# The gate product of an expert stage: one fp32 product against two fp32r products

## The chip, the cores and the metric

The kernel runs on one core of one Trainium2 chip. The metric is device time in microseconds (us). TensorE (PE in the rows) multiplies, VectorE (DVE), ScalarE (ACT) and GpSimd (POOL) work on tiles of 128 partitions, and SyncE (SP) issues the transfers. PEld is TensorE's weight load, which has a row of its own beside PE.

## The reference

It is a decoder trunk of two layers with 256 tokens and a width of 1024. Each layer ends with a retrieval over 128 x 128 single-neuron experts. For every token and each of 8 heads, 16 experts are chosen by two keys, and:

```
g   = softmax(sc)                                   # 16 chosen scores of a head
act = gelu(einsum('bchkd,bcd->bchk', u[eidx], h))
out = einsum('bchk,bchkd->bcd', g * act, v[eidx])   # eidx = i1 * 128 + i2
```

All inputs are float32.

## The kernel before

**The whole.** The two layers are one loop, so each edit acts twice. A layer has a mixer (input projections, three branches, output), then the choice of the experts, then the expert stage, in which the edit lies. The order on each engine is written out by hand, with semaphores between engines.

**The expert stage.** It doesn't gather. It multiplies all 16384 experts densely and weights them by a gate matrix. Expert rows come in 128 pieces of u and 128 of v, each 128 x 1024 floats (512 KB), in a ring of four. SyncE issues the load of piece m when TensorE is done with unit m-4. ScalarE rounds the piece to fp32r (`x_hi`, line 1411). POOL (for u) or VectorE (for v) subtracts that from the piece (`x_lo`, line 1416). TensorE multiplies the u piece with the tokens in 24 fp32r products of 256 columns (`u_unit`, `three_passes`, lines 360 to 362). ScalarE takes the result through GELU.

**The gate matrix.** For a token s, its 128 choices (8 heads x 16) each have a first key, a second key and a weight. They lie as columns of `choice` [128 choices, 3, 256 tokens]. The matrix of token s is the product of two one-hot matrices over the choices, the first scaled by the weights. Tokens go in 64 groups of four (`GB = 4`). For group g:

- VectorE compares a row of 0..127 with the keys and writes both one-hots of the four tokens into buffer g % 3 of `hots` (line 1828, 128 x 1024). It waits for the gate block g-3, which read that buffer.
- POOL scales the first one-hot of three tokens (line 1742), ScalarE that of the fourth (line 1699), each when VectorE is done.
- TensorE multiplies (line 1638), four fp32 products of 128 x 128 into one bank of three, and the trace shows eight matmuls and eight weight loads for it. I call this the gate block g.
- VectorE multiplies part of the activations with the result (line 1836), ScalarE copies the rest (line 1704), both in step g+3.

**The order.** The first 66 u units (`EARLY`) run before the first block. Then blocks 0 to 57 each are followed by unit 66+g (`MIXED = 58`), blocks 58 to 63 follow one another, then come the last four units, and then the v products (line 1657). On ScalarE step g is: `x_hi(66 + g)`, its part of scaling, the copy of the gates of g-3, and in every second step a GELU. On POOL step g is `x_lo(66 + g)` and then its scaling.

Of the kernel before, what the change touches and what calls it, by code (L numbers as in the profile page):

```python
# [22 lines left out]
ALU = mybir.AluOpType  # L23
ACT = mybir.ActivationFunctionType
F32 = mybir.dt.float32
# [5 lines left out]
P = 128  # L31
# [67 lines left out]
XR = 4  # L99
EARLY = 66  # L100
GB = 4
EXPERT_SMALL = 4 * (2 * XR * D + 2 * 512 + 2 * 2 * GB * P + 3 * S)


def constants():
# [46 lines left out]
def trunk(nc, x_in, pos_tok, pos_row, const, wstream, small, rows, ffn_row, subkeys, xstream, out):  # L152
    V, A, PE, PO = nc.vector, nc.scalar, nc.tensor, nc.gpsimd
    with ExitStack() as ctx:
# [72 lines left out]
        s_xu, s_uev, s_gated = sem("expert_unit_multiplied"), sem("expert_gelu"), sem("expert_gated")  # L227
        s_hot, s_wp, s_wa = sem("one_hots"), sem("one_hots_weighted_pool"), sem("one_hots_weighted_act")
        s_gates = sem("gates_spread")
        s_gev_v, s_gev_a = sem("gates_taken_dve"), sem("gates_taken_act")  # L230
        s_phi, s_plo, s_xffn = sem("probs_hi"), sem("probs_lo"), sem("x_ffn")
        s_store = sem("stored")
# [67 lines left out]
        with nc.Fori(0, L) as layer:  # L300
# [1218 lines left out]
            with ExitStack() as tmp:  # L1519
                sb("expert_pieces", [P, 2 * XR * D], F32, tmp)  # L1520
                pair_at = nc.sbuf_base
                sb("third_hot", [P, 2, 2, S], F32, tmp)
                p_hi = nc.alloc_sbuf_tensor_at("p_hi", [P, 2, 2, S], F32R, offset=pair_at)
                hot = sb("hot", [P, 2, 2, GB, P], F32, tmp)
                choice = sb("choice", [P, 3, S], F32, tmp)
                acts_at = nc.sbuf_base
                assert acts_at + 4 * EARLY * S == late_at
                acts = sb("acts", [P, NKEY, S], F32, tmp)
# [32 lines left out]
                MIXED = NKEY - EARLY - AFTER  # L1561
                LATE_FROM = LATE_PAIRS - AFTER // 2

                hot3 = nc.alloc_sbuf_tensor_at("hot3", [P, 2, GB, P], F32, offset=pair_at)

                def hots(g):

                    return (hot[:, 0], hot[:, 1], hot3[:])[g % 3]

                def gelu_step(q):  # L1570

# [25 lines left out]
                with nc.Block(no_gpsimd_drain=True) as block:  # L1597
# [5 lines left out]
                    @block.tensor  # L1603
                    def _(pe):
                        def u_unit(m):

                            b = ubank(m)[:, (m % 2) * S:(m % 2 + 1) * S]
                            r = m // 2 - UBANKS
                            if r >= 0 and m % 2 == 0:
                                pe.wait_ge(s_uev, r + 1)  # L1610
                                if r >= EARLY // 2:
                                    pe.wait_ge(s_gated, r - EARLY // 2 + 1)
                            pe.wait_ge(s_xlo_pool, m + 1)
                            w = [a[:, m % XR].rearrange("p (k c) -> p k c", k=KT) for a in (xr_hi, xr_lo)]
                            for k in range(KT):
                                mm = three_passes(b, [a[:, k, :] for a in w], [a[:, k, :] for a in feat],
                                                  k == 0, k == KT - 1)
                            mm.then_inc(s_xu, 1)

                        for m in range(EARLY):  # L1620
                            u_unit(m)
                            if m == EARLY - 5:

                                pe.wait_ge(s_chosen, 1)
                                for t in range(NT):
                                    for j in range(3):
                                        tr = PE.transpose(bank[t][:, j * P:(j + 1) * P], sel[:, t, j, :], ident)
                                    tr.then_inc(s_gt, 1)
                        for g in range(GT):
                            if g >= GBANKS:  # L1630
                                pe.wait_ge(s_gev_a, g - GBANKS + 1)
                                pe.wait_ge(s_gev_v, g - GBANKS + 1)
                            else:
                                pe.wait_ge(s_gttk, NT)
                            pe.wait_ge(s_wp, g + 1)
                            pe.wait_ge(s_wa, g + 1)
                            for j in range(GB):
                                mm = PE.matmul(bank[g % GBANKS][:, j * P:(j + 1) * P], hots(g)[:, 0, j, :], hots(g)[:, 1, j, :],  # L1638
                                               start=True, stop=True)
                            mm.then_inc(s_gates, 1)  # L1640
                            if g < MIXED:
                                u_unit(EARLY + g)
                        for m in range(EARLY + MIXED, NKEY):
                            u_unit(m)

                        pe.wait_ge(s_gev_v, GT)
                        pe.wait_ge(s_gev_a, GT)
                        for i in range(NKEY):
                            pe.wait_ge(s_plo, i // 2 + 1)
                            pe.wait_ge(s_xlo_dve, i + 1)  # L1650
                            m = VU + i
                            for t in range(NT):
                                ph = p_hi[:, pslot(i // 2), i % 2, t * P:(t + 1) * P]
                                pl = acts_lo[i // QUARTER][:, i % QUARTER, t * P:(t + 1) * P]
                                for p, w, first, last in ((ph, xr_hi, True, False), (ph, xr_lo, False, False), (pl, xr_hi, False, True)):
                                    for h in range(2):
                                        mm = PE.matmul(bank[2 * t + h][:], p, w[:, m % XR, h * 512:(h + 1) * 512],  # L1657
                                                       start=first and i == 0, stop=last and i == NKEY - 1)
                            mm.then_inc(s_xu, 1)

                    @block.scalar
                    def _(act):
# [27 lines left out]
                        for g in range(GT + LAG):  # L1690
                            if EARLY + g < NKEY:
                                x_hi(act, EARLY + g)
                            if g == 0:
                                act.wait_ge(s_gttk, NT)
                            if g < GT:

                                act.wait_ge(s_hot, g + 1)
                                h1, s = hots(g)[:, 0, GB - 1, :], GB * g + GB - 1
                                A.activation(h1, h1, ACT.Copy, scale=choice[:, 2, s:s + 1]).then_inc(s_wa, 1)
                            if g >= LAG:  # L1700

                                act.wait_ge(s_gev_v, g - LAG + 1)
                                a, b = spread(g - LAG, slice(EARLY + 2 * multiplied(g - LAG), NKEY))
                                A.activation(a, b, ACT.Copy).then_inc(s_gev_a, 1)
                            for q in range(LATE_FROM):
                                if gelu_step(q) == g:
                                    late_activations(q)
# [22 lines left out]
                    @block.gpsimd  # L1730
                    def _(pool):
                        for m in range(XR - 1, EARLY):
                            x_lo(pool, m)
                        for g in range(GT):
                            if EARLY + g < NKEY:
                                x_lo(pool, EARLY + g)
                            if g == 0:
                                pool.wait_ge(s_gttk, NT)

                            pool.wait_ge(s_hot, g + 1)  # L1740
                            h1, n = hots(g)[:, 0, 0:GB - 1, :], GB - 1
                            PO.tensor_tensor(h1, h1, over(choice[:, 2, GB * g:GB * g + n], P), ALU.mult).then_inc(s_wp, 1)

                    @block.vector
                    def _(dve):
# [77 lines left out]

                        for g in range(GT + LAG):
                            if g < GT:
                                if g >= 3:
                                    dve.wait_ge(s_gates, g - 2)
                                V.tensor_tensor(hots(g), iota.unsqueeze(1).unsqueeze(1).to_broadcast([P, 2, GB, NKEY]),  # L1828
                                                choice[:, 0:2, GB * g:GB * (g + 1)].unsqueeze(3).to_broadcast([P, 2, GB, NKEY]),
                                                ALU.is_equal).then_inc(s_hot, 1)  # L1830
                            if g >= LAG:

                                dve.wait_ge(s_gates, g - LAG + 1)
                                dve.wait_ge(s_uev, EARLY // 2 + multiplied(g - LAG))
                                a, b = spread(g - LAG, slice(0, EARLY + 2 * multiplied(g - LAG)))
                                V.tensor_tensor(a, a, b, ALU.mult).then_inc(s_gev_v, 1)
                            for q in range(LATE_FROM):
                                if gelu_step(q) + 1 == g:
                                    gated(q)
# [133 lines left out]
```

## Time and profile before

| what | us |
|---|---|
| median of 3 runs (lowest to highest) | 2935.26 (2932.39 to 2936.99) |
| the profiled execution | 2939.03 |
| its span | 2937.3 |
| TensorE busy in it | 2654.2 (90%) |
| VectorE, ScalarE, POOL busy | 1679.8, 1265.1, 986.3 |

The span reaches from the first to the last instruction in the profile. The ends of matmuls are modelled, so their starts are read and not their durations. A row of the timeline gives the start, the duration, engine, line and operation, what is written and read, and in brackets the idle time before it with what ended it.

### The profile page before, as it was taken

The numbers are of one execution on the slowest core, as the hardware profiler recorded it, in microseconds if no ns is written. First come the engines' busy times: TensorE is split into PE (matmuls) and PEld (weight loads), VectorE is DVE, ScalarE is ACT, GpSimd is POOL, SyncE is SP. The second block draws the span as 40 slices with busy tenths as digits, with TensorE's granted clock in tenths as the row PEclk, the third lists the DMA queues.
The fourth block names the chain that finished last, engine by engine and source line by source line (L and its number), as shares of the span: only waits on it lengthen the run. The fifth ranks groups of instructions, "written<-read, shape, count | busy, mean of one in ns | idle before, by whom it ended". The sixth has DMA issues, their size and how long they took to land. (4 is left out here: it accounts for less than half of the span.)

```text
span 2937.3 us, 45445 instructions
## 1 busy us (share of the span) xinstructions
PE 2654.2 (90%) x18238; PEld 2421.5 (82%) x18238; DVE 1679.8 (57%) x2523; ACT 1265.1 (43%) x1874; POOL 986.3 (34%) x476
## 2 busy tenths in 40 slices
PE   6988979689979999999979888877999799999998
PEld 5976768689979998888778777677999799978887
DVE  4881247639964454555558622575399645555554
ACT  3453344234435444444434443532344354444443
POOL 0004434008868880000000053340188688700000
PEclk9999989889989999999979988898999899999999
DMA  4433202325534435555554332033355344355554
GB/s 171 172 129 115 101 15 102 138 99 177 183 129 142 139 123 170 194 192 193 168 179 157 130 115 86 15 115 137 108 180 187 112 141 144 120 177 194 192 192 165
DMA packets 95080, 418.40 MB, mean 142 GB/s; under 512 B 10640, under 2 KB 11024, under 8 KB 77456
## 3 DMA queue, kind: packets, MB, share of 16 engines
q1 hardware_dynamic: 94864, 415.42, 41.7%
q8 instruction: 148, 2.42, 0.3%
q14 instruction: 68, 0.56, 0.1%
HBM read 414.33 MB, written 1.05 MB: 141 GB/s over the span
## 5 line engine op out<-in xcount | busy, mean ns | idle before, releaser
L1411 ACT ACTIVATE xr_hi<-xr 128x1024 fp32r<-128x1024 f32 x512 | 541.9, 1060 | 805.5 <-DMA xr<-in_xstream 804.7
L1416 POOL TENSOR_TENSOR xr_lo<-xr,xr_hi 128x1024 fp32r<-128x1024 f32 x256 | 631.3, 2472 | 427.1 <-ACT xr_hi L1411 426.5
L360 PE MATMUL bank<-featH,xr_hi 128*128 128x256 f32 x2048 | 592.5, 289 | 10.9 <-POOL xr_lo L1416 10.9
L361 PE MATMUL bank<-featL,xr_hi 128*128 128x256 f32 x2048 | 580.5, 283 | 0.0
L362 PE MATMUL bank<-featH,xr_lo 128*128 128x256 f32 x2048 | 580.1, 283 | 0.0
L1416 DVE TENSOR_TENSOR xr_lo<-xr,xr_hi 128x1024 fp32r<-128x1024 f32 x256 | 313.7, 1225 | 326.8 <-ACT xr_hi L1411 326.7
L349 POOL TENSOR_TENSOR ring_lo<-ring,ring_hi 128x2048 fp32r<-128x2048 f32 x36 | 168.7, 4687 | 905.8 <-ACT ring_hi L334 905.8
L360 PE MATMUL bank<-featH,ring_hi 128*128 128x256 f32 x1344 | 396.8, 295 | 31.3 <-PEq L742 19.9
L360 PEld LDWEIGHTS bank<-featH,xr_hi 128*128 128x128 f32 x2048 | 392.0, 191 | 12.8 <-POOL xr_lo L1416 11.3
L361 PEld LDWEIGHTS bank<-featL,xr_hi 128*128 128x128 f32 x2048 | 391.8, 191 | 0.0
L362 PEld LDWEIGHTS bank<-featH,xr_lo 128*128 128x128 f32 x2048 | 391.3, 191 | 0.0
L361 PE MATMUL bank<-featL,ring_hi 128*128 128x256 f32 x1344 | 385.1, 287 | 0.0
L362 PE MATMUL bank<-featH,ring_lo 128*128 128x256 f32 x1344 | 384.4, 286 | 0.0
L1657 PE MATMUL bank<-xr_hi,p_hi 128*128 128x512 f32 x1024 | 317.4, 391 | 7.7 <-DVE acts_lo L1846 7.7
L334 ACT ACTIVATE ring_hi<-ring 128x2048 fp32r<-128x2048 f32 x124 | 236.5, 1909 | 187.7 <-PE bank L362 127.7
L1657 PE MATMUL bank<-xr_lo,p_hi 128*128 128x512 f32 x1024 | 316.8, 391 | 0.0
L1657 PE MATMUL bank<-xr_hi,acts_lo 128*128 128x512 f32 x1024 | 316.5, 391 | 0.0
L1828 DVE TENSOR_TENSOR hot<-bank,choice 128x1024 f32<-128x1024 f32 x128 | 156.3, 1224 | 249.6 <-PE bank L1638 249.5
L360 PEld LDWEIGHTS bank<-featH,ring_hi 128*128 128x128 f32 x1344 | 262.0, 195 | 41.8 <-issue 36.6
L361 PEld LDWEIGHTS bank<-featL,ring_hi 128*128 128x128 f32 x1344 | 261.7, 195 | 4.4 <-issue 4.4
L362 PEld LDWEIGHTS bank<-featH,ring_lo 128*128 128x128 f32 x1344 | 261.2, 194 | 0.0
L349 DVE TENSOR_TENSOR ring_lo<-ring,ring_hi 128x2048 fp32r<-128x2048 f32 x88 | 209.1, 2378 | 88.1 <-ACT ring_hi L334 87.2
(317 smaller groups left out, 4270.6 us busy)
## 6 DMA issues: line engine op xcount, KB each, us to landing
xr<-in_xstream SPq DMA_DIRECT2D x512, 512.0 KB, 3.3
ring<-in_wstream SPq DMA_DIRECT2D x132, 1024.0 KB, 4.8
smw<-in_small SPq DMA_DIRECT2D x2, 1238.0 KB, 7.9
subk<-in_subkeys SPq DMA_DIRECT2D x2, 1024.0 KB, 6.5
x<-in_x SPq DMA_DIRECT2D x1, 1024.0 KB, 7.7
g_row<-in_ffn_row SPq DMA_DIRECT2D x2, 512.0 KB, 4.3
out<-x SPq DMA_DIRECT2D x1, 1024.0 KB, 4.7
cst<-in_const SPq DMA_DIRECT2D x1, 432.0 KB, 3.1
```

Of the source, the lines that this page charges most:

```text
L334: A.activation(ring_hi[:, nth(u) % HIS], ring[:, u % RING], ACT.Copy).then_inc(s_hi, 1)
L349: (PO if on_pool(u) else V).tensor_tensor(ring_lo[:, u % RING], ring[:, u % RING], ring_hi[:, nth(u) % HIS].bitcast(F32), ALU.subtract).th ...
L360: PE.matmul(o, s_hi_lo[0], m_hi_lo[0], start=first, stop=False)
L361: PE.matmul(o, s_hi_lo[0], m_hi_lo[1], start=False, stop=False)
L362: return PE.matmul(o, s_hi_lo[1], m_hi_lo[0], start=False, stop=last)
L1411: A.activation(xr_hi[:, m % XR], xr[:, m % XR], ACT.Copy).then_inc(s_xhi, 1)
L1416: (PO if m < NKEY else V).tensor_tensor(xr_lo[:, m % XR], xr[:, m % XR], xr_hi[:, m % XR].bitcast(F32), ALU.subtract).then_inc(s_xlo_pool ...
L1657: mm = PE.matmul(bank[2 * t + h][:], p, w[:, m % XR, h * 512:(h + 1) * 512], start=first and i == 0, stop=last and i == NKEY - 1)
L1828: V.tensor_tensor(hots(g), iota.unsqueeze(1).unsqueeze(1).to_broadcast([P, 2, GB, NKEY]), choice[:, 0:2, GB * g:GB * (g + 1)].unsqueeze(3) ...
```

## The change

The weight of the choices is split into a high half (rounded to fp32r, `gate_hi`) and the rest. The first one-hot is scaled by each: ScalarE writes the high product of all four tokens into a third part of the buffer, then POOL multiplies the one-hot in place with the low half, for all four tokens and after ScalarE. TensorE adds both products, low and high, in PSUM. The one-hots become fp32r. The buffers of `hots` go from three to two, so VectorE's comparison waits for block g-2 and ScalarE waits for it as well. The high half is made once per layer, by ScalarE (a copy of 128 x 256) and the low half by POOL (a subtraction of 128 x 256), both inside step 0 and ahead of its scaling.

```diff
-EXPERT_SMALL = 4 * (2 * XR * D + 2 * 512 + 2 * 2 * GB * P + 3 * S)
+EXPERT_SMALL = 4 * (2 * XR * D + 2 * 3 * GB * P + 4 * S)
...
-                hot = sb("hot", [P, 2, 2, GB, P], F32, tmp)
+                hot = sb("hot", [P, 2, 3, GB, P], F32R, tmp)
+                gate_hi = sb("gate_hi", [P, S], F32R, tmp)
...
-                    return (hot[:, 0], hot[:, 1], hot3[:])[g % 3]
+                    return hot[:, g % 2]
...
                             for j in range(GB):
-                                mm = PE.matmul(bank[g % GBANKS][:, j * P:(j + 1) * P], hots(g)[:, 0, j, :], hots(g)[:, 1, j, :],
-                                               start=True, stop=True)
+                                for part in (2, 0):
+                                    mm = PE.matmul(bank[g % GBANKS][:, j * P:(j + 1) * P], hots(g)[:, part, j, :], hots(g)[:, 1, j, :],
+                                                   start=(part == 2), stop=(part == 0))
...
                             if g == 0:
                                 act.wait_ge(s_gttk, NT)
+                                A.activation(gate_hi[:], choice[:, 2, :], ACT.Copy).then_inc(s_ghi, 1)
+                                act.wait_ge(s_ghi, 1)
                             if g < GT:
                                 act.wait_ge(s_hot, g + 1)
-                                h1, s = hots(g)[:, 0, GB - 1, :], GB * g + GB - 1
-                                A.activation(h1, h1, ACT.Copy, scale=choice[:, 2, s:s + 1]).then_inc(s_wa, 1)
+                                if g >= 2:
+                                    act.wait_ge(s_gates, g - 1)
+                                for j in range(GB):
+                                    n = GB * g + j
+                                    w = A.activation(hots(g)[:, 2, j, :], hots(g)[:, 0, j, :].bitcast(F32), ACT.Copy,
+                                                     scale=gate_hi[:, n:n + 1].bitcast(F32))
+                                w.then_inc(s_wa, 1)
...
                             if g == 0:
-                                pool.wait_ge(s_gttk, NT)
-
-                            pool.wait_ge(s_hot, g + 1)
-                            h1, n = hots(g)[:, 0, 0:GB - 1, :], GB - 1
-                            PO.tensor_tensor(h1, h1, over(choice[:, 2, GB * g:GB * g + n], P), ALU.mult).then_inc(s_wp, 1)
+                                pool.wait_ge(s_ghi, 1)
+                                PO.tensor_tensor(choice[:, 2, :], choice[:, 2, :], gate_hi[:].bitcast(F32), ALU.subtract).then_inc(s_glo, 1)
+                                pool.wait_ge(s_glo, 1)
+
+                            pool.wait_ge(s_wa, g + 1)
+                            h1 = hots(g)[:, 0]
+                            PO.tensor_tensor(h1, h1.bitcast(F32), over(choice[:, 2, GB * g:GB * (g + 1)], P), ALU.mult).then_inc(s_wp, 1)
...
-                                if g >= 3:
-                                    dve.wait_ge(s_gates, g - 2)
-                                V.tensor_tensor(hots(g), iota.unsqueeze(1).unsqueeze(1).to_broadcast([P, 2, GB, NKEY]),
+                                if g >= 2:
+                                    dve.wait_ge(s_gates, g - 1)
+                                V.tensor_tensor(hots(g)[:, 0:2], iota.unsqueeze(1).unsqueeze(1).to_broadcast([P, 2, GB, NKEY]),
```

## Rows read from the trace of the kernel before

**Rows 1.** The page: busy time by engine, and the chain that ended last.

```profile
PE 2654.2 (90%) x18238; PEld 2421.5 (82%) x18238; DVE 1679.8 (57%) x2523; ACT 1265.1 (43%) x1874; POOL 986.3 (34%) x476
...
PE 20%; DVE 7%; issue 1%; POOL 0%; DMA 0%; ACT 0%; SPq 0%; DVEq 0%; POOLq 0%; ACTq 0%
```

**Rows 2.** Table by stretches: us, then busy time per engine, PEclk, DMA share, GB/s.

```profile
1000.00:1080.00 80.00, 80.00 (x688) 80.00 (x687) 41.59 (x53) 38.49 (x87) 68.97 (x45) 1.00 0.42 139
...
1090.00:1100.00 10.00, 6.51 (x33) 6.38 (x34) 4.81 (x7) 3.42 (x11) 5.50 (x6) 0.66 0.01 2
```

**Rows 3.** Timeline of TensorE, one group of the middle.

```profile
1000.57 1.05 PE L1638 MATMUL bank<-hot 128*128 128x128 f32 x8
...
1001.58 0.28 PE L361 MATMUL bank<-featL,xr_hi 128*128 128x256 f32 x1
...
1004.30 1.05 PE L1638 MATMUL bank<-hot 128*128 128x128 f32 x8
```

**Rows 4.** Timeline of TensorE, first fp32r products with 64 columns.

```profile
52.26 0.19 PE L360 MATMUL bank<-ring_hi,featH 128*128 128x64 f32 x1
...
52.29 0.27 PE L361 MATMUL bank<-ring_lo,featH 128*128 128x64 f32 x1
...
52.40 0.28 PE L362 MATMUL bank<-ring_hi,featL 128*128 128x64 f32 x1
```

**Rows 5.** Timeline of VectorE, the comparison that follows the block at 1000.57.

```profile
1001.66 1.22 DVE L1828 TENSOR_TENSOR hot<-bank,choice 128x1024 f32<-128x1024 f32 x1 [2.04 <-PE bank L1638]
```

**Rows 6.** Timeline of ScalarE, one step of the middle.

```profile
1004.04 1.06 ACT L1411 ACTIVATE xr_hi<-xr 128x1024 fp32r<-128x1024 f32 x1 [1.53 <-DMA xr<-in_xstream]
1005.00 0.39 ACT L1699 ACTIVATE hot<-hot,choice 128x128 f32<-128x128 f32 x1
1005.30 0.24 ACT L1704 ACTIVATE acts<-bank 128x112 f32<-128x112 f32 x1
```

**Rows 7.** Timeline of POOL in the middle.

```profile
1004.31 0.86 POOL L1742 TENSOR_TENSOR hot<-hot,choice 128x384 f32<-128x384 f32 x1
1005.18 2.41 POOL L1416 TENSOR_TENSOR xr_lo<-xr,xr_hi 128x1024 fp32r<-128x1024 f32 x1
1007.54 0.83 POOL L1742 TENSOR_TENSOR hot<-hot,choice 128x384 f32<-128x384 f32 x1
```

**Rows 8.** Timeline of the beginning, POOL, TensorE and ScalarE.

```profile
867.43 0.82 POOL L1742 TENSOR_TENSOR hot<-hot,choice 128x384 f32<-128x384 f32 x1
868.21 2.35 POOL L1416 TENSOR_TENSOR xr_lo<-xr,xr_hi 128x1024 fp32r<-128x1024 f32 x1
...
868.35 2.05 PE L1638 MATMUL bank<-hot 128*128 128x128 f32 x8 [4.89 <-POOL hot L1742]
...
872.03 0.38 ACT L1704 ACTIVATE acts<-bank 128x248 f32<-128x248 f32 x1
```

**Rows 9.** Timeline of the end in layer one, blocks 58 to 63 and what follows.

```profile
1086.38 1.06 ACT L1411 ACTIVATE xr_hi<-xr 128x1024 fp32r<-128x1024 f32 x1 [0.99 <-DMA xr<-in_xstream]
...
1086.51 1.05 PE L1638 MATMUL bank<-hot 128*128 128x128 f32 x8
...
1091.05 1.13 PE L1638 MATMUL bank<-hot 128*128 128x128 f32 x8 [1.97 <-POOL hot L1742]
...
1091.23 2.35 POOL L1416 TENSOR_TENSOR xr_lo<-xr,xr_hi 128x1024 fp32r<-128x1024 f32 x1 [0.44 <-ACT xr_hi L1411]
...
1094.62 5.46 PE L1638 MATMUL bank<-hot 128*128 128x128 f32 x24 [2.45 <-POOL hot L1742]
...
1099.74 0.49 PE L360 MATMUL bank<-featH,xr_hi 128*128 128x256 f32 x1
```

**Rows 10.** Timeline of TensorE, the same end in layer two.

```profile
2557.45 4.57 PE L1638 MATMUL bank<-hot 128*128 128x128 f32 x24 [1.98 <-POOL hot L1742]
...
2561.77 0.36 PE L360 MATMUL bank<-featH,xr_hi 128*128 128x256 f32 x1
```

**Rows 11.** The line that issues the expert loads, 1000 to 1020 us.

```profile
DMA to landing us min/median/max: 3.1/3.2/4.2
```

More of the change, by code:

```diff
@@ L229, in trunk @@
         s_gates = sem("gates_spread")
+        s_ghi, s_glo = sem("gate_weights_hi"), sem("gate_weights_lo")
         s_gev_v, s_gev_a = sem("gates_taken_dve"), sem("gates_taken_act")
@@ L1521, in trunk @@
                 pair_at = nc.sbuf_base
-                sb("third_hot", [P, 2, 2, S], F32, tmp)
+                hot = sb("hot", [P, 2, 3, GB, P], F32R, tmp)
                 p_hi = nc.alloc_sbuf_tensor_at("p_hi", [P, 2, 2, S], F32R, offset=pair_at)
-                hot = sb("hot", [P, 2, 2, GB, P], F32, tmp)
                 choice = sb("choice", [P, 3, S], F32, tmp)
+                gate_hi = sb("gate_hi", [P, S], F32R, tmp)
                 acts_at = nc.sbuf_base
@@ L1562, in trunk @@
                 LATE_FROM = LATE_PAIRS - AFTER // 2
-                hot3 = nc.alloc_sbuf_tensor_at("hot3", [P, 2, GB, P], F32, offset=pair_at)
                 def hots(g):
-                    return (hot[:, 0], hot[:, 1], hot3[:])[g % 3]
+                    return hot[:, g % 2]
                 def gelu_step(q):
```

## The prediction

> **What bounds the kernel now.** I first read the busy shares and the chain of waits. TensorE is busy for 90% of the span, and the chain that ended last runs mostly through it [rows 1]. The edited lines lie in the stretch in which the gate product of group g alternates with the u unit of expert row 66+g, 57 times after the first (g = 1 to 57), in each of the two layers. So next I read the table by stretches there. From 1000 to 1080 us TensorE and its weight loads are busy all the time at a granted clock of 1.00, POOL for 86% of it, VectorE and ScalarE for about half. From 1090 to 1100, the end of that stretch, TensorE is busy 65% at a mean clock of 0.66 [rows 2]. The reader is to see two regimes: a middle in which only TensorE's own time counts, and a beginning and an end in which TensorE waits for the makers of the one-hots.
>
> The timeline of TensorE gives the middle's period. Gate products start at 1000.57 and again at 1004.30: 3.73 us [rows 3]. Between 1001.58 and 1004.30 lie 23 products of 256 columns, 2.72 / 23 = 0.118 us each, so the unit's 24 take 2.84. The gate block (8 instructions, two for each of four fp32 products) costs 3.73 - 2.84 = 0.89 us, 0.111 us an instruction.
>
> **The change part by part.**
>
> *TensorE.* Four fp32 products of two instructions each become eight fp32r products of one. The number of weight loads and matmuls, eight each, stays. What does an fp32r product with 128 columns cost? No row before has it. From above the nearest is the 256-column one, 0.118. From below it is the 64-column one of a projection unit [rows 4]. Its first product starts at 52.26, the second at 52.29, the third at 52.40, and the later ones keep the last distance. So the columns stream in 0.03 us (64 columns at 2.4 GHz in one pass is 0.027), and after the first each has to wait 0.11 us all the same. What it waits for is its own load of 128 columns of weights. A 128-column stream of 0.053 us would hide behind that load as the 64-column one does. I take 0.111, which makes 8 x 0.111 = 0.89 us a block: the same as now. Over 2 x 58 groups that with units gives 0. The bound above is 8 x (0.118 - 0.111) x 116 = +6.5 us. Downward the weight loads exclude a gain, unless they too get quicker (a rival, below).
>
> The Trainium skill has a rule that speaks for the change (FP8 and Floating Point Precision, TensorE Precision Notes): true FP32 takes four passes through the array, reduced precision one. By it two passes of four go, half of the block, 0.45 us a group; by the row nothing goes, since the loads, not the passes, pace the block.
>
> *VectorE.* The comparison that writes the one-hots keeps its 1024 elements, 1.22 us. Only two buffers are left instead of three. So the comparison of group g now waits for gate block g-2, not g-3. A comparison starts 1.66 - 0.57 = 1.09 us after the start of the block that frees it [rows 5].
>
> *ScalarE.* One scaled copy of 128 elements becomes four. A copy comes 0.30 us before the next instruction and lasts 0.39 [rows 6], so four take 3 x 0.30 + 0.39 = 1.29, and +0.90 us a group. ScalarE's sum for a group in the middle is then 0.96 for the split of the expert weights, 1.20, 0.15 and 0.3 to 0.8 for GELU and the taken gates: at most 3.1 of 3.73.
>
> *POOL.* The multiplication grows from 384 to 512 elements. It held POOL for 5.18 - 4.31 = 0.87 us [rows 7], or 0.78 in the first group [rows 8]. I take 1.10 (1.04 to 1.16), +0.27. The subtraction of one expert row holds it for 7.54 - 5.18 = 2.36. Sum 3.46 us of 3.73: 93%, still under TensorE's period. Also it must now come after ScalarE's four copies, where the two ran side by side.
>
> *Does the middle still hide the longer chain?* Count from the end of unit 62+g, which issues the load of row 66+g. That lands 3.1 to 4.2 us after its issue, 3.2 in the median [rows 11], is split by 4.5 and subtracted by POOL by 7.0. The comparison of group g waits for block g-2, which starts at 3.73, so it runs from 4.8 to 6.1; ScalarE's copies to 7.4; POOL's multiplication to 8.5. Block g is due at 3 x 3.73 = 11.2. So 2.7 us of slack are left, and the landing scatters by only 1. What lies behind the waiting ScalarE is the next weight split (not due before 8.2), behind the waiting POOL the next subtraction, done at 10.9 and needed at 15.8. The middle costs 0. Were the cover gone, a group could not be quicker than POOL's 3.46, so even then nothing is lost.
>
> *Beginning.* TensorE stands 4.89 us before block 0, until POOL's first multiplication, 867.43 + 0.82 [rows 8]. POOL gains ahead of that a subtraction of 256 elements with a link (0.55 + 0.1, from 2.36 us for 1024), and the longer multiplication (+0.27). ScalarE's copy of 256 elements is bounded by 0.38 for 248; that and its four copies end at about 866.8, behind POOL's own subtraction, so they are hidden. +0.95 us a layer, 1.9 in all.
>
> *End.* Groups 58 to 63 have no unit behind their block, so no unit hides the makers. Before, blocks 58, 60 and 61 start at 1086.51, 1091.05 and 1094.62, the last three blocks run back to back, and the remaining units start at 1099.74 [rows 9]. Blocks 60 and 61 wait for POOL, whose 126th and 127th subtractions sit ahead of the multiplications. After: ScalarE reaches split 126 at 1087.2 and not 1086.38 (behind the four copies of group 59, which end at 1086.4, and a GELU). POOL subtracts to 1090.6 and multiplies to 1091.7; block 60 at 1091.9 (+0.8). POOL goes on with 127 to 1094.05 and multiplies to 1095.15; block 61 at 1095.35 (+0.7). From there two buffers rule: from a block's start to the start of the block two later it is 1.09 + 1.22 + 1.29 + 1.10 and about 0.25 of handing over = 4.95 us, and a half clock adds 0.9 to 1.0 to it. Block 62 then starts at 1096.9, block 63 at 1095.35 + 4.95 = 1100.3, or 1101.3 if block 61 runs at the half clock. It ends 0.9 or 1.7 later. The units start at 1101.2 to 1103.0: +1.5 to +3.3. In the second layer block 61 starts at 2557.45 and the units at 2561.77 [rows 10]; the same sum gives 2564.0 to 2565.8: +2.2 to +4.0. TensorE idles more than before here, and its clock was down already, so I take values near the upper ends, 3.0 + 3.5 = 6.5 us. Everything after is queued behind these units (loads 128 and on, the last GELUs, the v products), so the delay stays.
>
> *Sum.* 0 + 0 + 1.9 + 6.5 = +8.4 us. The profiled execution took 2939.0 us (span 2937.3), so 2947.4 by its own account. It lies 3.8 above the median of the runs, 2935.26, so I forecast **2943.7**. Bounds of this case: ends 1.9 + 3.7 = +5.6 below, 1.9 + 7.3 + 2 (units that start at the half clock) + 6.5 (wider products) = +17.7 above.
>
> **The rivals.**
>
> *A. The product gets quicker after all (faster).* The mechanism is a weight load that costs fp32r products of 128 columns less than 0.11. Then the block could fall to 8 x 0.053 = 0.43, the period to 3.27, and POOL's 3.46 becomes the bound: (3.73 - 3.46) x 114 = -31 us, with +8.4 at the ends -22: 2913. It decides from 0.102 us a product downward, where 8 x 0.009 x 116 = 8.4. Against it: the loads of one-pass products in rows 4 show no such thing at the same 128 x 128 weights.
>
> The Trainium skill (TensorE: Matmul & The Clock Gate, Back-to-back issue gap) gives about 81 ns for a sustained load and product at 128 columns. By that estimate the block takes 0.65, -0.24 a group, -28 in all, and 2916 with the ends.
>
> *B. A narrow fp32r product costs more than a wide one.* If below 256 columns it took four passes, 128 columns would stream 0.213 us: (8 x 0.213 - 0.89) x 116 = +94, 3038 or more with the ends. The spacing of 0.11 at 64 columns would fit that too (four passes are 0.107); the 0.03 between the first two starts does not.
>
> *C. The ends hide it.* The clock stays up, the second buffer is free sooner, or POOL's waits shrink: +1 to +5, 2936 to 2940. For it: in the second layer the last blocks ran quicker than in the first.
>
> *D. POOL becomes the bound.* It needs a multiplication over 1.37 us. At 1.45, which the 384-element rows make unlikely, it would be 0.08 x 114 = +9 more: 2953.
>
> **How the numbers follow.** No change to be told is within 0.2%, 5.9 us. Forecast 0.60, A 0.10, B 0.03, C 0.22, D 0.05. The forecast's case is slower nearly throughout (0.57 of 0.60), B and D are slower: 0.65. C and the forecast's low edge are the same: 0.25. Faster 0.10. The range leaves out A, B and the outer part of D: 2936 to 2952.
>
> **What would show it.** Right: 8 gate matmuls a group about 0.11 apart, a period of 3.73 in the middle; POOL busy 93% there; four copies at 0.30 on ScalarE; block 0 about 1 us later against the last early unit; about 2.5 us between blocks 61 and 63 each, and 2 to 4 us from block 58 to the remaining units more than before. Wrong: any period but 3.73 in the middle, above all one of 3.46, or ends that keep their 13.2 us from block 58 to the units.

## The result

The changed kernel is slower. Its median over 20 runs is 2947.84 us, against 2936.15 for the kernel before over 20 runs beside it: the ratio is 1.0038, 95% interval [1.0028, 1.0048], or +11.2 us (8 to 14). One of the changed kernel's 20 runs took 8016.86 us, nothing shows why, and the ratio leaves it out. The forecast was +8.4. The profiled execution took 2947.55 us with a span of 2945.8, against 2939.03 and 2937.3: +8.5.

**The middle.** The timeline of TensorE in the changed kernel, first and last period between blocks 1 and 58 of layer one, against [rows 3]:

```profile
875.21 1.00 PE L1638 MATMUL bank<-hot 128*128 128x128 f32 x8
...
878.94 1.00 PE L1638 MATMUL bank<-hot 128*128 128x128 f32 x8
...
1084.28 1.00 PE L1638 MATMUL bank<-hot 128*128 128x128 f32 x8
...
1088.01 1.00 PE L1638 MATMUL bank<-hot 128*128 128x128 f32 x8
```

57 periods take 1088.01 - 875.21 = 212.80 us, 3.733 each. Before it was 212.97, 3.736. The product is split differently, and a group gains only 0.003 us.

The starts inside a block show what has changed and what has not. These are the first three starts of a block, in the kernel before and in the changed one (rows of TensorE say f32 for fp32r too, and a row's count is of the matmuls that a narrow window caught):

```profile
1000.57 0.27 PE L1638 MATMUL bank<-hot 128*128 128x128 f32 x1
1000.68 0.39 PE L1638 MATMUL bank<-hot 128*128 128x128 f32 x2
1000.79 0.39 PE L1638 MATMUL bank<-hot 128*128 128x128 f32 x2
```

```profile
1002.14 0.22 PE L1638 MATMUL bank<-hot 128*128 128x128 f32 x1
1002.20 0.39 PE L1638 MATMUL bank<-hot 128*128 128x128 f32 x2
1002.32 0.39 PE L1638 MATMUL bank<-hot 128*128 128x128 f32 x2
```

Before, the second matmul starts 0.11 us after the first, and so does each later one. After, the second starts 0.06 after the first, so the product itself has become shorter. But the third starts 0.12 after the second, and the later ones 0.11 apart: they wait for something that did not get shorter.

The table by stretches of the changed kernel (columns as in [rows 2]), the same 80 us:

```profile
1000.00:1080.00 80.00, 80.00 (x688) 80.00 (x687) 42.31 (x55) 57.21 (x150) 74.12 (x44) 1.00 0.44 144
```

TensorE runs as many instructions as before. ScalarE went from 38.5 to 57.2 us of 80, POOL from 69.0 to 74.1 (93%), and neither shows in the time.

**The makers.** The timeline of POOL in the changed kernel's middle, against [rows 7], and the lines on the one-hots from the list by tile (minimum, median and maximum in ns):

```profile
1003.06 1.06 POOL L1751 TENSOR_TENSOR hot<-hot,choice 128x512 fp32r<-128x512 f32 x1
1004.06 2.41 POOL L1417 TENSOR_TENSOR xr_lo<-xr,xr_hi 128x1024 fp32r<-128x1024 f32 x1
```

```profile
L1704 ACT ACTIVATE hot<-hot,gate_hi x512: 383/391/408, 865.6 to 2564.7; 128x128 fp32r<-128x128 f32 x171
L1837 DVE TENSOR_TENSOR hot<-bank,choice x128: 1216/1225/1226, 852.4 to 2562.5; 128x1024 fp32r<-128x1024 f32 x128
L1751 POOL TENSOR_TENSOR hot<-hot,choice x128: 1032/1040/1077, 868.5 to 2565.1; 128x512 fp32r<-128x512 f32 x128
```

POOL's multiplication holds it for 1.00 us, the lower side of what was taken. The comparison keeps 1.225.

**The beginning.** The timeline of the changed kernel from the last early unit to block 0, ScalarE, POOL and TensorE, against [rows 8]:

```profile
865.21 0.41 ACT L1695 ACTIVATE gate_hi<-choice 128x256 fp32r<-128x256 f32 x1
...
867.69 0.72 POOL L1746 TENSOR_TENSOR choice<-choice,gate_hi 128x256 f32<-128x256 f32 x1
868.49 1.04 POOL L1751 TENSOR_TENSOR hot<-hot,choice 128x512 fp32r<-128x512 f32 x1
...
869.63 1.94 PE L1638 MATMUL bank<-hot 128*128 128x128 f32 x8 [5.90 <-POOL hot L1751]
```

POOL starts the multiplication 0.80 us after the start of its new subtraction. TensorE waits 5.90 us and not 4.89.

**The end.** The timeline of TensorE from block 58 to the first v product, layer one, against [rows 9]:

```profile
1088.01 1.00 PE L1638 MATMUL bank<-hot 128*128 128x128 f32 x8
1089.24 1.08 PE L1638 MATMUL bank<-hot 128*128 128x128 f32 x8 [0.22 <-POOL hot L1751]
1093.15 1.94 PE L1638 MATMUL bank<-hot 128*128 128x128 f32 x8 [2.83 <-DVE acts L1845]
...
1096.46 1.94 PE L1638 MATMUL bank<-hot 128*128 128x128 f32 x8 [1.38 <-POOL hot L1751]
1099.04 1.94 PE L1638 MATMUL bank<-hot 128*128 128x128 f32 x8 [0.64 <-POOL hot L1751]
1102.35 1.94 PE L1638 MATMUL bank<-hot 128*128 128x128 f32 x8 [1.38 <-POOL hot L1751]
1104.09 0.52 PE L361 MATMUL bank<-featH,xr_hi 128*128 128x256 f32 x1
...
1121.66 0.71 PE L1657 MATMUL bank<-xr_hi,p_hi 128*128 128x512 f32 x2 [3.81 <-DVE acts_lo L1855]
```

The last blocks no longer run back to back, each waits for its makers. From block 61 to block 63 it is 5.89 us, from block 60 to 62 also 5.89. The reader is to see the chain itself in the other engines' timelines, here the makers of group 63:

```profile
1098.44 1.23 DVE L1837 TENSOR_TENSOR hot<-bank,choice 128x1024 fp32r<-128x1024 f32 x1 [0.96 <-PE bank L1638]
...
1099.70 1.28 ACT L1704 ACTIVATE hot<-hot,gate_hi 128x128 fp32r<-128x128 f32 x4 [1.96 <-DVE hot L1837]
...
1101.06 1.04 POOL L1751 TENSOR_TENSOR hot<-hot,choice 128x512 fp32r<-128x512 f32 x1 [2.27 <-ACT hot L1704]
```

The row of block 60 (1093.15) names VectorE, whose work on the bank ended last. POOL's multiplication for that block starts at 1091.86, 1.29 ahead of it, the same distance as for block 63, so POOL alone would have held it as long.

Block 61 starts at 1096.46. The comparison of group 63 starts 1.98 later (the block at the half clock), the four copies 1.26 after that, the multiplication 1.36 after that and block 63 1.29 after that.

**The units behind the end**, which the prediction had only at the edge of its range. The table by stretches from the first of the four last units to the last, of the kernel before and of the changed kernel, layer one:

```profile
1099.70:1111.50 11.80, 11.77 (x98) 11.56 (x97) 3.57 (x4) 2.79 (x4) 0.00 (x0) 0.99 0.40 133
```

```profile
1104.10:1117.80 13.70, 13.70 (x97) 13.55 (x97) 3.55 (x4) 2.79 (x4) 0.00 (x0) 0.82 0.34 113
```

The same instructions take 1.9 us longer at a mean clock of 0.82 and not 0.99.

**Where the time went**, from the starts of blocks, units and v products in both traces (us, after minus before):

| stretch | layer 1 | layer 2 |
|---|---|---|
| wait ahead of block 0 | +1.01 | +1.02 |
| block 0 to block 1 | +0.39 | -0.62 |
| blocks 1 to 58, the middle | -0.17 | -0.19 |
| block 58 to the last four units | 16.08 - 13.23 = +2.85 | 16.15 - 12.54 = +3.61 |
| these units to the first v product | 17.57 - 15.58 = +1.99 | 17.67 - 15.44 = +2.23 |

That is 12.1 us. The spans differ by 8.5: 0.3 more was lost ahead of the first stretch, and 3.8 came back between the first v product of layer one and the last early unit of layer two. The first v products of layer one ran at a mean clock of 0.74 over their first 10 us before and 0.83 after, which is part of it. The rest isn't explained. This part of the program is the same in both kernels, and from the first v product of layer one to block 0 of layer two it took 1214.45 us before, 1211.68 after, 1215.42 with two buffers alone and 1210.92 with serial makers alone: it differs by some us from profile to profile. So it is luck that the spans differ by almost exactly the forecast +8.4. The medians of all runs differ by 11.7, closer to the 12.1.

### The profile page after: what moved, and what is told of

It is laid out like the page before. It is cut to its first block and busy times, and to the rows that moved or that the text cites. A ratio compares the mean times of both kernels' runs of the same rounds, so it can differ in the third digit from the quotient of the medians.

```text
span 2945.8 us, 45957 instructions
## 1 busy us (share of the span) xinstructions
PE 2657.4 (90%) x18238; PEld 2423.2 (82%) x18238; DVE 1677.7 (57%) x2523; ACT 1382.9 (47%) x2260; POOL 1011.3 (34%) x478
## 5 line engine op out<-in xcount | busy, mean ns | idle before, releaser
L361 PEld LDWEIGHTS bank<-featH,xr_hi 128*128 128x128 f32 x2048 | 393.0, 192 | 12.1 <-POOL xr_lo L1417 10.2
L1837 DVE TENSOR_TENSOR hot<-bank,choice 128x1024 fp32r<-128x1024 f32 x128 | 156.6, 1225 | 265.9 <-PE bank L1638 265.9
```

What stands on the lines that cost most here:

```text
L361: PE.matmul(o, s_hi_lo[0], m_hi_lo[0], start=first, stop=False)
L1837: V.tensor_tensor(hots(g)[:, 0:2], iota.unsqueeze(1).unsqueeze(1).to_broadcast([P, 2, GB, NKEY]), choice[:, 0:2, GB * g:GB * (g + 1)].unsq ...
```

## The experiments

Each ratio is to the kernel before, run beside it.

### TensorE's part alone

```diff
-                hot = sb("hot", [P, 2, 2, GB, P], F32, tmp)
+                hot = sb("hot", [P, 2, 2, GB, P], F32R, tmp)
...
-                                mm = PE.matmul(bank[g % GBANKS][:, j * P:(j + 1) * P], hots(g)[:, 0, j, :], hots(g)[:, 1, j, :],
-                                               start=True, stop=True)
+                                for part in range(2):
+                                    mm = PE.matmul(bank[g % GBANKS][:, j * P:(j + 1) * P], hots(g)[:, 0, j, :], hots(g)[:, 1, j, :],
+                                                   start=(part == 0), stop=(part == 1))
...
```

(The cuts leave out the same change of type for the third buffer and for what the scaling reads.)

> The kernel before with only TensorE's part of the change: fp32r one-hots, and the same fp32r product issued twice for each token (the gates come out doubled). Makers and three buffers as before. Theory, each product is paced by its own weight load of about 0.111 us: the block stays 0.89 us, the middle's period 3.73, block 58 to the last units 13.2 us, the time within 3 us of before. Rival, the passes pace it: eight one-pass products of 128 columns take 0.43, the period falls to 3.3, the time by 50 us. Rival, narrow fp32r products take four passes: period 4.5, +94 us.

Measured: 1.0013 [1.0000, 1.0026], +4 us. Two blocks of the middle, TensorE's timeline:

```profile
1000.82 1.00 PE L1639 MATMUL bank<-hot 128*128 128x128 f32 x8
1004.55 1.00 PE L1639 MATMUL bank<-hot 128*128 128x128 f32 x8
```

3.73 us, with eight loads and eight products as before. Both rivals fall. The time came out at +4, just outside the 3 us that were expected, but its interval (0 to 8) reaches down to no change. The makers keep their work and their order, and yet the four last units run slower, here the first layer's by stretches:

```profile
1096.40:1108.90 12.50, 12.46 (x97) 12.25 (x97) 3.58 (x4) 2.79 (x5) 0.00 (x0) 0.92 0.38 125
```

The mean clock is 0.92, against 0.99 before over the same units. From the first of them to the first v product it is 16.38 us and 16.39, against 15.58 and 15.44. So in this profile the fp32r product does cost something, though not where it stands. From block 58 to the last units it is 13.44 and 13.59 us, against 13.23 and 12.54.

### One product

```diff
-                hot = sb("hot", [P, 2, 2, GB, P], F32, tmp)
+                hot = sb("hot", [P, 2, 2, GB, P], F32R, tmp)
...
```

(The cuts leave out the same as in the run above.)

> The kernel before with one fp32r product for each token in place of the fp32 one (the low half of the weights is left out): four loads and products a group. Theory: 4 x 0.111 = 0.45, period 3.29, 0.44 x 114 = -50 us, and some 3 us less at the ends, where four products at the half clock take 0.85 and not 1.7: -53 us. Rival, the passes pace it: 0.21 a block, but POOL's 3.13 to 3.2 a group becomes the bound: -62 to -68 us.

Measured: 0.9816 [0.9800, 0.9832], -54 us. The timeline of TensorE:

```profile
1003.06 0.56 PE L1638 MATMUL bank<-hot 128*128 128x128 f32 x4
1006.35 0.56 PE L1638 MATMUL bank<-hot 128*128 128x128 f32 x4
```

The 57 periods from block 1 to block 58 take 187.34 us, 3.287 each, 0.447 less for four loads and four products less: 0.112 us for a load with its product. This is the price that no row before had.

This run halves loads and products together, so by itself it doesn't say which of the two paces the block. Two rows of the kernel before do. Both are of fp32 products of 64 columns at a granted clock of 1.00. The first has weights of 15 columns, the second of 128:

```profile
256.62 1.07 PE L797 MATMUL bank<-smw,lxT 128*15 128x64 f32 x16
449.12 1.00 PE L945 MATMUL bank<-xbcT,qT 128*128 128x64 f32 x8
```

With 15 columns of weights the 16 matmuls start 0.056 us apart. With 128 they start 0.11 apart, except for the second, which comes 0.055 after the first. The moving columns are the same and each matmul has a load of its own in both rows. So what costs 0.11 is the load of 128 columns, and neither the product nor a fixed price of an instruction.

### Two buffers alone

```diff
-                    return (hot[:, 0], hot[:, 1], hot3[:])[g % 3]
+                    return hot[:, g % 2]
...
-                                if g >= 3:
-                                    dve.wait_ge(s_gates, g - 2)
+                                if g >= 2:
+                                    dve.wait_ge(s_gates, g - 1)
```

> The kernel before with two one-hot buffers in place of three, nothing else. With parallel makers two groups need 1.09 + 1.22 + 0.82 + 0.3 = 3.4 us, 1.7 a group, which is what a block at the half clock takes anyway. Theory (the end is lost only where long makers and two buffers meet): 0 to +2 us in all, block 58 to the last units 13.2 to 14. Rival, the missing buffer alone costs the end: +6 us, 16 us from block 58 to the units.

Measured: 1.0005 [0.9995, 1.0015], +1.5 us. From block 58 to the last units it is 14.55 us in layer one and 13.66 in layer two, against 13.23 and 12.54. Layer one lies above the 13.2 to 14 that were expected, and far from the rival's 16. Block 63 starts 4.47 us after block 61 in both layers (1102.29 and 1097.82 in the first), where the changed kernel takes 5.89.

### Serial makers alone

```diff
-                                h1, s = hots(g)[:, 0, GB - 1, :], GB * g + GB - 1
-                                A.activation(h1, h1, ACT.Copy, scale=choice[:, 2, s:s + 1]).then_inc(s_wa, 1)
+                                for j in range(GB):
+                                    h1, s = hots(g)[:, 0, j, :], GB * g + j
+                                    w = A.activation(h1, h1, ACT.Copy, scale=choice[:, 2, s:s + 1])
+                                w.then_inc(s_wa, 1)
...
-                            pool.wait_ge(s_hot, g + 1)
-                            h1, n = hots(g)[:, 0, 0:GB - 1, :], GB - 1
+                            pool.wait_ge(s_wa, g + 1)
+                            h1, n = hots(g)[:, 0], GB
```

> The kernel before, three buffers and fp32 products, but with ScalarE scaling all four one-hots and POOL multiplying all four again after it (the weights enter squared). Theory: start +0.27 a layer from POOL's longer multiplication; end +0.7 a layer, since the third buffer lets the makers run ahead; middle 3.73: +2 us in all. Rival, the serial chain alone costs the end: +2.8 to +3.6 a layer, +7 us in all.

Measured: 1.0009 [1.0000, 1.0019], +2.6 us. The end takes 12.66 and 13.59 us, -0.6 and +1.1, where +0.7 was expected. With a third buffer the last three blocks stay back to back:

```profile
1095.95 4.45 PE L1638 MATMUL bank<-hot 128*128 128x128 f32 x24 [1.87 <-POOL hot L1744]
```

How much such an end differs by itself can be read from the run with the early start (below), which leaves this stretch as it was before: it took 13.49 and 13.41 us there, so the kernel before's 12.54 is at the low side. Against 12.5 to 13.5, serial makers alone are no loss, two buffers alone (14.55, 13.66) are at most a small one, and TensorE's part alone (13.44, 13.59) is none. In the changed kernel and with the halves made early it takes 16.06 to 16.16 us. So no part alone makes the end of the changed kernel. Long makers on two buffers do, with two fp32r products or with one (15.83 and 15.85 in the changed kernel without its low product). No run has them with the fp32 product. The chain of makers is as long here as in the changed kernel, but it is shared over three buffers.

### The halves made early

```diff
+                            if m == EARLY - 3:
+                                act.wait_ge(s_gttk, NT)
+                                A.activation(gate_hi[:], choice[:, 2, :], ACT.Copy).then_inc(s_ghi, 1)
+                                act.wait_ge(s_ghi, 1)
                             if m == EARLY - 7:
...
+                        pool.wait_ge(s_ghi, 1)
+                        PO.tensor_tensor(choice[:, 2, :], choice[:, 2, :], gate_hi[:].bitcast(F32), ALU.subtract).then_inc(s_glo, 1)
+                        pool.wait_ge(s_glo, 1)
                         for g in range(GT):
...
```

(The same lines leave step 0 of both engines.)

> The changed kernel with the two halves of the weights made ahead of step 0, in time in which ScalarE and POOL wait. Theory: of the 1.0 us that the start lost a layer, the subtraction of 256 elements and its link are 0.65 to 0.75 and go, the longer multiplication stays: TensorE waits 5.2 us before block 0 and not 5.9, the time is about 1.4 us under the changed kernel's (+10 us against before). Rival, the start is set by ScalarE's copies and not by POOL: the wait stays 5.9.

Measured: 1.0046 [1.0029, 1.0062], +13.5 us (9 to 18), where +10 was expected. TensorE's wait ahead of block 0 is what was expected:

```profile
869.95 1.94 PE L1638 MATMUL bank<-hot 128*128 128x128 f32 x8 [5.23 <-POOL hot L1752]
876.41 1.00 PE L1638 MATMUL bank<-hot 128*128 128x128 f32 x8
```

The wait is 0.67 us shorter, so POOL's subtraction was two thirds of the start's loss. The time shows no gain, but its interval is far wider than the 1.4 us that were expected. The trace doesn't settle it either. From block 0 to block 1 it is 6.46 us here (6.53 in layer two) at a mean clock of 0.55, against 5.58 and 5.85 in the changed kernel at 0.65 and 0.62. But the same stretch took 5.20 us in layer one and 6.47 in layer two of the kernel before (0.71 and 0.54), with the same instructions, and in exchange the units before the v products took 1.0 and 1.2 us less here than in the changed kernel. What TensorE gets back from a shorter wait depends on when the clock comes back, and one profile doesn't show an average of that.

### Fewer uncovered blocks

```diff
-                AFTER = 4
+                AFTER = 2
...
                             x_hi(act, VU + q - LATE_FROM + 1)
+                        x_hi(act, VU + 2)
...
                             x_lo(dve, VU + q - LATE_FROM + 1)
+                        x_lo(dve, VU + 2)
```

> The changed kernel with two units behind the last blocks and not four (AFTER = 2): blocks 58 and 59 get a unit to hide their makers. Theory (uncovered blocks cost the chain of makers, 2.5 us each, and keep the clock down): from block 58 to the first v product some 26 to 28 us in place of 33.7, so 10 to 14 us under the changed kernel, within 4 us of before. Rival, the end is a fixed delay from the last splits and GELUs: the stretch stays over 32 us, the time within 3 us of the changed kernel's.

Measured: 1.0025 [1.0016, 1.0034], 7 us over before, so about 4 under the changed kernel and not the 10 to 14 expected. From block 58 to the first v product it is 29.3 us in both layers (1088.86 to 1118.15 in the first), in place of 33.7. The rival falls by the trace, since the stretch is under 32 us. The time alone would not have told (4 us under the changed kernel, where the rival allowed 3). The theory's 26 to 28 was too hopeful as well: four uncovered blocks still cost their chain, and the wait ahead of the v products grew from 3.8 to 4.8. The trace gives 4.4 us a layer, 8.8 in all, the time only half of that; where the rest was lost isn't explained.

### The start and both ends of the kernel before

```diff
-                            if m + XR - 1 < EARLY:
+                            if m + XR - 1 < EARLY + 1:
                                 x_hi(act, m + XR - 1)
...
+                            if m == EARLY - 3:
+                                act.wait_ge(s_gttk, NT)
+                                act.wait_ge(s_hot, 1)
+                                h1 = hots(0)[:, 0, GB - 1, :]
+                                A.activation(h1, h1, ACT.Copy, scale=choice[:, 2, GB - 1:GB]).then_inc(s_wa, 1)
...
                             PO.tensor_tensor(h1, h1, over(choice[:, 2, GB * g:GB * g + n], P), ALU.mult).then_inc(s_wp, 1)
+                            if g == 0:
+                                x_lo(pool, EARLY)
```

(With it the split of row 66 and its subtraction leave step 0.)

> The kernel before with the weight split of row 66 and the scaling of group 0 ahead of the last early unit, in time in which their engines wait. Theory (the start is only a matter of order): the 4.9 us that TensorE waits before block 0 go, and the half clock after it: -10 to -14 us in all. Rival, a load or the comparison is what block 0 really waits for: under 2 us a layer go.

Measured: 0.9953 [0.9939, 0.9968], -14 us. Block 0 now follows the last early unit with no gap:

```profile
865.43 0.28 PE L362 MATMUL bank<-featH,xr_lo 128*128 128x256 f32 x1
865.55 1.05 PE L1638 MATMUL bank<-hot 128*128 128x128 f32 x8
```

The same with AFTER = 2, edited as above:

> The kernel before with the early start of the run above and two units behind the last blocks and not four. Theory: -10 to -14 us from the start and -3 to -4 us a layer from the end, -16 to -22 us in all. Rival, both save the same idle time once: no more than the run with the start alone.

Measured: 0.9924 [0.9909, 0.9940], -22 us (median 2914.41). This version computes what the kernel before computes, and it beats both. The end gave more than expected in the trace: from block 58 to the first v product it is 22.67 and 22.59 us, against 29.24 and 29.20 with the early start alone.

### The bound that stood behind TensorE

```diff
-                                for part in (2, 0):
+                                for part in (2,):
...
-                                                   start=(part == 2), stop=(part == 0))
+                                                   start=True, stop=True)
```

> The changed kernel without its low product (makers unchanged, four loads and products a group). It tests what the prediction took for the next bound. Theory: TensorE alone would run the middle at 3.29 us, but POOL's subtraction and longer multiplication need 2.35 + 1.00 = 3.35, so POOL becomes the bound: period 3.35 to 3.40, POOL busy over 97%, 38 to 44 us under the changed kernel in the middle and some 3 at the ends: -30 to -36 us against before. Rival, POOL keeps up: 3.29, -41 us against before or more.

Measured: 0.9887 [0.9866, 0.9909], -33 us. Its table by stretches and POOL's timeline:

```profile
1000.00:1060.00 60.00, 60.00 (x503) 59.81 (x502) 34.92 (x45) 47.86 (x126) 60.00 (x36) 1.00 0.46 157
```

```profile
1000.82 2.45 POOL L1417 TENSOR_TENSOR xr_lo<-xr,xr_hi 128x1024 fp32r<-128x1024 f32 x1
1003.17 1.09 POOL L1751 TENSOR_TENSOR hot<-hot,choice 128x512 fp32r<-128x512 f32 x1
1004.17 2.45 POOL L1417 TENSOR_TENSOR xr_lo<-xr,xr_hi 128x1024 fp32r<-128x1024 f32 x1
```

POOL is busy all the time, in a period of 1004.17 - 1000.82 = 3.35 us. Had the changed kernel's product really become quicker, it would have stopped here, as the first rival said (with 3.46).

### Everything that helped

One fp32r product with both ends:

> The kernel before with one fp32r product for each token (the low half of the weights is left out), the early start of group 0 and two units behind the last blocks. Theory: the parts lie in different stretches and add: -54 from the middle, -22 from the ends, -72 to -78 us. Rival: the shorter middle brings the makers to their limit at its ends, and under -65 us is left.

Measured: 0.9754 [0.9735, 0.9774], -72 us (median 2862.92). The two parts had given -54 and -22, so within the interval (-78 to -66) they add. It leaves the low half of the weights out, so it is coarser than both kernels: it shows what the loads cost and is no replacement.

## Why the prediction was right

The direction, the place and the range held. The forecast was 3 us too low, and one term of its sum, the clock's, was put at nothing and measured over 4.

- **TensorE's block stays 0.89 us.** Period 3.733, forecast 3.73. The 64-column products of [rows 4] told the price of the load, and one product in place of two (0.112 a piece) confirmed it. The Trainium skill says that true FP32 takes four passes through the array (FP8 and Floating Point Precision, TensorE Precision Notes). The trace agrees: before, the two matmuls of a product start 0.11 apart, twice the 0.053 that 128 columns need at 2.4 GHz, and the first fp32r product is followed after 0.06. So the passes were halved, but the block wasn't, since from the second product on the load takes 0.11 either way. The estimate of 81 ns from another page of the Trainium skill (TensorE: Matmul & The Clock Gate, Back-to-back issue gap) isn't borne out here: it is 112.
- **The middle hides the longer makers.** POOL is busy for 93%, forecast 93%, although the multiplication held it for 1.00 us and not the 1.10 that were taken: the busy share counts a row's whole duration, 1.06.
- **The beginning.** +1.01 and +1.02, forecast +0.95. Of it 0.80 is POOL's subtraction with its link (taken 0.65) and the rest the longer multiplication (taken 0.27).
- **The end.** +2.85 and +3.61, forecast 3.0 and 3.5. The single blocks, too: with the trace shifted by 1.50, block 60 came 0.25 earlier than worked out, block 61 0.4 earlier, block 62 0.6 later, block 63 within the two values given, the units at 1102.6 of 1101.2 to 1103.0. From a block to the one two later it is 5.89, forecast 4.95 and up to 1 for the half clock.
- **What was mis-sized is the clock's term.** It stood only in the upper bound ("units that start at the half clock", 2 us in all) and was not taken. It measured 1.99 + 2.23 us. The run with TensorE's part alone suggests that some of it comes with the product itself: there the units' stretch took 16.4 us in both layers against 15.6 and 15.4, and the time +4 us (0 to 8), with makers and buffers as before. The forecast for that part was 0. The range held all the same because its upper bound also had 6.5 us for wider products, and nothing came of those.
- **The parts and the whole.** TensorE's part +4, two buffers +1.5, serial makers +2.6 make +8 of +11, and the subtraction of the halves is in none of them. Each interval is some 3 to 4 us wide to either side, so the times can't show an interplay of the parts. The traces show one for the end of layer one: +2.9 against +1.3 (two buffers), -0.6 (serial makers) and +0.2 (TensorE's part). In layer two the same parts make +1.1, +1.1 and +1.1 of +3.6, but there the kernel before's own end was short.

Open: why the clock came back later behind one-pass products. With four units behind the last blocks, the stretch from these units to the first v product took 15.4 to 15.9 us in the profiles of four kernels with fp32 products, apart from 16.55 once (two buffers, layer one). It took 16.4 to 17.7 in all five with fp32r products: the changed kernel, TensorE's part alone, one product, the halves made early, and the changed kernel without its low product. That is one profile each, and no run separates the cause.

## What to carry to other kernels

Count the weight loads before the passes: here a product whose columns stream in less time (0.06 us) than its weights load (0.11) cost the load, and halving its passes while keeping its loads gained nothing. An edit that makes helpers longer can be free for the 57 groups in which TensorE has other work, and be paid in the six in which it hasn't. So cost the ends of a pipeline one block at a time, with the number of buffers and the clock. Such ends can be mended by order alone: on the kernel before, that was worth 22 us, twice what this change cost.

## What the runs showed of the hardware

- A fp32 product of 128 x 128 by 128 columns appears as two matmuls with two weight loads, 0.11 us each. A fp32r product is one of each. The first of a block is followed after 0.06 us, the later ones take 0.112 us each at the full clock too.
- Matmuls of 64 fp32 columns start 0.056 us apart with 15 columns of weights and 0.11 with 128, each with its own load. The same floor of 0.11 stands under fp32r products of 64 columns [rows 4] and of 128.
- At the half clock the block of eight takes 1.74 us (1102.35 to 1104.09), about twice its 0.84 at the full clock.
- ScalarE's four copies of 128 elements take 1.28 us together (0.39 for one), POOL's multiplication 1.00 us for 512 elements and 0.78 to 0.87 for 384, its subtraction of 256 elements 0.72 with 0.08 of handing over.
- Block 0 and the 24 products behind it took 5.2 us at a mean clock of 0.71 and 6.5 at 0.54 in the two layers of the kernel before.
